# Latent attention in steps of two heads, with the rotated products on the two row halves of TensorE

## The chip, the cores and the metric

The kernel runs on one core of one Trainium2 chip. The metric is the device time of one execution in microseconds; the time before is the median of three runs.

## What is computed

Two blocks one after the other over 1024 tokens of 1024 channels. The first has a windowed attention, a gated linear recurrence and a delta-rule recurrence. The second prepends 16 meta tokens (length L = 1040) and has two layers: a pooling mixer with a mixture of experts, then latent attention with a second mixture of experts. The change touches the latent attention alone:

```python
c_kv = rmsnorm(c[..., :KV_LORA_RANK], kv_lat_norm)            # 256 wide
k_rope = apply_rope(c[..., KV_LORA_RANK:], cos, sin)           # 64 wide, one for all heads
k_nope = einsum('blr,rhd->blhd', c_kv, w_uk)                   # 8 heads of 128
v = einsum('blr,rhd->blhd', c_kv, w_uv)
q = einsum('blr,rhd->blhd', cq, w_uq)                          # nope 128 + rope 64 per head
# for each block of 128 queries, causal over all keys up to it
s = (q_nope . k_nope + q_rope . k_rope) * ATTN_SCALE
p = softmax(where(kpos <= qpos, s, NEG_INF))
o = p @ v
```

## The kernel before

All operands are fp32. A matmul written once with `mm` (line 221) stands in the profile as two MATMUL records with a weight load each; a transpose (lines 2123, 2775) stands there as one.

The latent attention (`pe_mla`, `act_mla`, `dve_mla`, lines 2732 to 2877) works on 64 tiles: 8 heads by 8 blocks of 128 queries. A tile of query block qi has 16 + 128 (qi + 1) key columns, so 144 for block 0 and 1040 for block 7. `attend(it)` gives the tile of turn `it`: heads in order, and inside a head the blocks in the order 7, 0, 6, 1, 5, 2, 4, 3 (`TURNS`). `mla_items` is the one list from which all three engines take their work, each its own share:

- d = 0, scores: TensorE multiplies the 128-wide part (`qn`, `kn`) and the rotated part into one score bank. The rotated key `kr2` is kept twice, each copy zero on one half of the partitions, so that the rotated product is a full 128-row matmul of `qrT` (two heads on the two halves of the partitions) against the copy of the head. VectorE adds the mask on the diagonal block and takes the row maximum (lines 2849 to 2856); ScalarE takes the exponential with its sum (line 2820).
- d = 1, VectorE alone: reciprocal and scaling of the probabilities in SBUF (lines 2863, 2865).
- d = 2, TensorE transposes the probabilities by 128 keys (line 2775), in groups of four to a bank; ScalarE copies the first group out (line 2828), VectorE the others (line 2872).
- d = 3, TensorE multiplies values by probabilities (128-column records at line 221), ScalarE copies the 128x128 result (line 2832).

At turn `it` every engine does d = 3 of tile it-3, d = 2 of tile it-2, d = 1 of tile it-1 and d = 0 of tile it, in this order. Ahead of them stands at most one of the 5 items that project the next head's query and key (`qk_items`; ScalarE copies at line 2808) and one of the 9 that project the next pair's values (`value_items`; copies at line 2800).

PSUM: two score banks of 1024 columns (`sc`), and a ring of four banks of 512 columns (`sd`, "side banks") that values, projections, transposes, results and the last 16 score columns of a block-7 tile (`sc2`) take in the order of `side_order`. The user of a side bank waits until the copy of the fourth user before it has been made:

```python
self._before[key] = [self._empty[keys[q - len(banks)]]] if q >= len(banks) else []
```

There are three buffers of probabilities (`Pb`), two of transposed probabilities (`PTb`). Outside this stage the first block's windowed attention (`pe_swa`, line 517) already multiplies on 64 of the 128 rows; inside one score bank it writes two heads of one row half, in the next bank two heads of the other:

```python
            hh = ORDER[2 * b + j]          # ORDER = [0, 2, 1, 3, 4, 6, 5, 7]
            pr = slice(64 * (hh % 2), 64 * (hh % 2) + 64)
            m = mm(e, pv[:, j, c0:], qT[pr, hh // 2, P * n:P * (n + 1)], kd[pr, hh // 4, k0:k0 + wd], True, True)
```

Of the kernel before, what the change touches and what calls it, by code (L numbers as in the profile page):

```python
# [10 lines left out]
ALU = mybir.AluOpType  # L11
# [3 lines left out]
P = 128  # L15
# [174 lines left out]
def build(nc, io):  # L190
    ctx = ExitStack()
    with ctx:
# [1408 lines left out]
        ckvT, kr2, qrT = take(2, L), [take(L), take(L)], take(4, T)  # L1601
# [839 lines left out]
        for d, s in turns(NS, LAT):  # L2441
# [4 lines left out]
        lat_w, lat_sq, lat_root, lat_rows, lat_rms, lat_k, lat_q, kr_zero = (  # L2446
            signal("latent_" + n) for n in ("weights", "squares", "root", "rows", "rms", "key", "query", "key_zero"))
# [3 lines left out]
        def pool_latent(e):  # L2451
            for s in range(NS):
                if s == 2:
# [61 lines left out]
        def act_latent(e):  # L2515
            for d, s in turns(NS, LAT):
# [33 lines left out]
                elif d == 5:  # L2550
# [3 lines left out]
                    e.activation(kr2[0][0:64, pos:pos + n], four(la.bank[key])[0:64, 2, 0:n], ACT.Copy, bias=0.0).then_inc(*S.up())  # L2554
                    e.activation(kr2[1][64:P, pos:pos + n], four(la.bank[key])[64:P, 2, 0:n], ACT.Copy, bias=0.0).then_inc(*la.drain(key, "S"))
# [77 lines left out]
        after_latent = la.totals + [(lat_q.sem, NT), (kr_zero.sem, 2), (lat_w.sem, 5)]  # L2633
# [14 lines left out]
        TURNS = [NT - 1 - i // 2 if i % 2 == 0 else i // 2 for i in range(NT)]  # L2648
# [8 lines left out]
        def mla_items():  # L2657

            yield from value_items(0) + qk_items(0)
            values = []  # L2660
            for it in range(NT * MH + 3):
                hh, turn = divmod(it, NT)
                if hh < MH:
                    if turn == 0:
                        nexts = qk_items(hh + 1) if hh + 1 < MH else []
                        if hh % 2 == 0 and hh // 2 + 1 < MH // 2:
                            values = value_items(hh // 2 + 1)
                    if nexts:
                        yield nexts.pop(0)
                    if values and (hh % 2 or turn >= 4):  # L2670
                        yield values.pop(0)
                for d in (3, 2, 1, 0):
                    if 0 <= it - d < NT * MH:
                        yield ("at", d, it - d)

        def attend(it):

            hh, turn = divmod(it, NT)
            qi = TURNS[turn]
# [14 lines left out]
        for item in mla_items():  # L2694
            if item[0] in ("v", "qk"):
                side_order.append((item, "S"))
            else:
                _, d, it = item
                hh, qi, _, _, _, parts = attend(it)
                if d == 0:  # L2700
# [16 lines left out]
        def last_scores(hh):  # L2717
            return sc.full(("sc", NT * hh + NT - 1))
# [12 lines left out]

        def pe_mla(e):
            wait_all(e, after_latent)
            for item in mla_items():
                if item[0] == "v":
                    _, pair, s = item
                    pos, n = SLOT[s]
                    wait_all(e, sd.free(item))
                    for k in range(2):
                        m = mm(e, sd.bank[item][0:n, 0:2 * VH], ckvT[:, k, pos:pos + n], w_uv[:, k, 2 * VH * pair:2 * VH * (pair + 1)],  # L2740
                               k == 0, k == 1)
                    m.then_inc(*sd.fill(item))
                    continue
                if item[0] == "qk":
                    _, hh, i = item
                    what, c0, c1 = PROJ[i]
                    w_, src, nk = (w_uq, cqT, 3) if what == "q" else (w_uk, ckvT, 2)
                    wait_all(e, sd.free(item))
                    for k in range(nk):
                        m = mm(e, sd.bank[item][:, 0:c1 - c0], w_[:, k, P * hh:P * (hh + 1)], src[:, k, c0:c1], k == 0, k == nk - 1)  # L2750
                    m.then_inc(*sd.fill(item))
                    continue
                _, d, it = item
                hh, qi, pos, n, kc, parts = attend(it)
                mine = slice(P * qi, P * qi + P)
                pb, ptb = Pb[it % 3], PTb[it % 2]
                if d == 0:
                    if it % NT == 0:
                        e.wait_ge(*sd.empty(("qk", hh, len(PROJ) - 1)))
# [390 lines left out]
```

## Time and profile before

| | |
|---|---|
| median of 3 runs | 2169.54 us (2168.1 to 2173.68) |
| profiled execution | 2170.03 us, of which its span 2168.3 us |
| TensorE matmul busy | 1961.4 us (90%) |
| VectorE busy | 809.5 us (37%) |
| ScalarE busy | 531.4 us (25%) |
| latent attention stage | from 1280.3 to 1642.6 us of the span |

Read it from the stage, not from the whole: the busy time of each engine in the stretches of the stage, then what TensorE waited for in it, then the groups of matmuls by shape. PE is TensorE's matmuls, PEld its weight loads, DVE VectorE, ACT ScalarE, POOL GpSimd. The granted clock (PEclk) is 1.00 at 2.4 GHz and 0.50 at 1.2 GHz.

### The profile page before, as it was taken

The numbers are of one execution on the slowest core, as the hardware profiler recorded it, in microseconds if no ns is written. First come the engines' busy times: TensorE is split into PE (matmuls) and PEld (weight loads), VectorE is DVE, ScalarE is ACT, GpSimd is POOL, SyncE is SP. The second block draws the span as 40 slices with busy tenths as digits, with TensorE's granted clock in tenths as the row PEclk, the third lists the DMA queues.
The fourth block names the chain that finished last, engine by engine and source line by source line (L and its number), as shares of the span: only waits on it lengthen the run. The fifth ranks groups of instructions, "written<-read, shape, count | busy, mean of one in ns | idle before, by whom it ended". The sixth has DMA issues, their size and how long they took to land. (4 is left out here: it accounts for less than half of the span.)

```text
span 2168.3 us, 28117 instructions
## 1 busy us (share of the span) xinstructions
PE 1961.4 (90%) x10975; PEld 1146.7 (53%) x10975; DVE 809.5 (37%) x1863; ACT 531.4 (25%) x1290; POOL 189.3 (9%) x283
## 2 busy tenths in 40 slices
PE   8999999889997958999976999999999985999990
PEld 4545554478543944444434656777675553444440
DVE  1114556766353452111115534434352124111115
ACT  1003233433111311111122433333331110111112
POOL 0000002001162201000002000000000000000003
PEclk9999999889998967999998999999999986999995
DMA  3500100020021146999984000000010026999987
GB/s 136 213 34 11 39 20 4 1 81 4 2 98 44 49 204 245 404 423 425 424 368 158 23 1 1 1 1 1 1 78 23 29 81 278 379 426 423 425 354 263
DMA packets 51388, 334.66 MB, mean 154 GB/s; under 512 B 6832, under 2 KB 7152, under 8 KB 33200
## 3 DMA queue, kind: packets, MB, share of 16 engines
q1 hardware_dynamic: 39376, 289.63, 32.9%
q0 software_dynamic: 11872, 43.13, 5.5%
q8 instruction: 92, 1.51, 0.3%
q14 instruction: 48, 0.39, 0.0%
HBM read 285.48 MB, written 47.25 MB: 153 GB/s over the span
## 5 line engine op out<-in xcount | busy, mean ns | idle before, releaser
L221 PE MATMUL psum<-arena 128*128 128x512 f32 (+12 forms) x9584 | 1817.1, 384 | 117.5 <-DVE arena L2052 26.7
L221 PEld LDWEIGHTS psum<-arena 128*128 128x128 f32 (+3 forms) x9584 | 994.5, 169 | 887.3 <-issue 774.8
L2162 DVE TENSOR_TENSOR arena<-psum,arena 128x256 f32<-128x256 f32 x50 | 21.2, 425 | 429.5 <-ACT arena L2212 429.5
L1541 ACT ACTIVATE arena<-arena 128x1024 f32<-128x1024 f32 x43 | 45.4, 1056 | 255.1 <-DVE arena L2907 105.6
L2248 POOL DMA_INDIRECT arena<-xn_rows,arena x50 | 47.3, 945 | 672.4 <-PE psum L2123 447.9
L2212 ACT ACTIVATE arena<-psum 128x256 f32<-128x256 f32 x50 | 19.3, 385 | 327.6 <-PE psum L221 327.6
L2820 ACT ACTIVATE arena<-psum,arena 128x1024 f32<-128x1024 f32 (+8 forms) x72 | 50.2, 699 | 188.6 <-DVE arena L2856 188.6
L1242 ACT ACTIVATE arena<-psum 128x256 f32<-128x256 f32 (+3 forms) x128 | 44.0, 356 | 103.3 <-PE psum L221 92.2
L2205 ACT ACTIVATE arena<-psum 128x512 f32<-128x512 f32 x50 | 29.9, 597 | 148.0 <-PE psum L221 148.0
L2123 PE MATMUL psum<-arena 128*128 128x128 f32 x400 | 53.7, 279 | 10.0 <-DMA arena<-xn_rows,arena 10.0
L2849 DVE TENSOR_TENSOR psum<-psum,arena 128x128 f32<-128x128 f32 (+2 forms) x72 | 20.3, 283 | 103.5 <-PE psum L221 103.2
L2356 DVE SCALAR_TENSOR_TENSOR arena<-arena 128x1024 f32<-128x1024 f32 (+1 forms) x34 | 43.6, 1281 | 35.0 <-DMA arena<-expert_rows,arena 33.3
L2235 DVE COPY arena<-psum 128x512 f32<-128x512 f32 x50 | 34.6, 692 | 54.0 <-PE psum L221 54.0
L2193 ACT ACTIVATE arena<-psum 128x512 f32<-128x512 f32 x50 | 29.9, 598 | 93.2 <-PE psum L2123 93.2
L2123 PEld LDWEIGHTS psum<-arena 128*128 128x128 f32 x400 | 46.6, 145 | 11.4 <-DMA arena<-xn_rows,arena 10.3
L2362 POOL DMA_INDIRECT arena<-expert_rows,arena x34 | 35.4, 1042 | 187.4 <-issue 130.0
L2851 DVE TENSOR_REDUCE arena<-psum 128x1 f32<-128x1024 f32 (+8 forms) x72 | 50.8, 706 | 2.5
L2872 DVE COPY arena<-psum 128x512 f32<-128x512 f32 (+3 forms) x48 | 22.8, 490 | 76.0 <-PE psum L2775 75.9
L2775 PE MATMUL psum<-arena 128*128 128x128 f32 x352 | 48.9, 273 | 0.0
L384 ACT ACTIVATE arena<-psum 128x512 f32<-128x512 f32 (+1 forms) x26 | 15.5, 597 | 128.5 <-PE psum L221 128.5
L2907 DVE TENSOR_TENSOR arena<-arena,psum 128x512 f32<-128x512 f32 x16 | 11.0, 688 | 84.3 <-PE psum L221 84.3
L398 DVE TENSOR_TENSOR arena<-psum,arena 128x512 f32<-128x512 f32 x16 | 10.9, 689 | 84.3 <-ACT arena L379 84.0
(304 smaller groups left out, 1303.4 us busy)
## 6 DMA issues: line engine op xcount, KB each, us to landing
arena<-in_w_exp SPq DMA_DIRECT2D x64, 2048.0 KB, 20.0
arena<-in_w_exp SPq DMA_DIRECT2D x64, 1024.0 KB, 19.9
expert_rows<-arena SPq DMA_DIRECT2D x66, 512.0 KB, 15.3
arena<-in_x SPq DMA_DIRECT2D x16, 512.0 KB, 4.1
xn_rows<-arena SPq DMA_DIRECT2D x16, 512.0 KB, 2.6
arena<-in_w_out SPq DMA_DIRECT2D x8, 512.0 KB, 7.7
arena<-in_w_o SPq DMA_DIRECT2D x1, 4096.0 KB, 13.1
out<-arena SPq DMA_DIRECT2D x8, 512.0 KB, 5.6
```

What stands on the lines that cost most here:

```text
L221: return e.matmul(out, lhsT, rhs, start=start, stop=stop, skip_group_check=True)
L1242: e.activation(dst, src, ACT.Copy, bias=0.0).then_inc(*ring.drain((i, name), "S"))
L1541: return e.activation(junk, h[:, s, :], ACT.Square, accum_out=sq_sum[:, s:s + 1])
L2123: m = e.transpose(four(ring.bank[key])[:, k, :], xe[:, P * (4 * hf + k):P * (4 * hf + k + 1)], ident)
L2193: e.activation(y.xt[b % 2][:, 4:8, :], four(y.ex.bank[key]), ACT.Copy, bias=0.0).then_inc(*y.ex.drain(key, "S"))
L2235: e.tensor_copy(y.y[b % 3][:, half_cols(0)], y.ex.bank[key]).then_inc(*y.ex.drain(key, "V"))
L2248: e.indirect_dma_start(out=xe, out_offset=None, in_=xn_dram[:, :], in_offset=bass.IndirectOffsetOnAxis(idx.bitcast(I32)[:, block:block + 1 ...
L2356: e.scalar_tensor_tensor(out=h[0:n, s, :], in0=c[j][0:n, :], scalar=gates[0:n, s, j:j + 1], in1=h[0:n, s, :], op0=ALU.mult, op1=ALU.add).t ...
L2362: e.indirect_dma_start(out=c[j][0:n, :], out_offset=None, in_=y_dram[:, :], in_offset=bass.IndirectOffsetOnAxis(dest.bitcast(I32)[0:n, s, ...
L2775: m = e.transpose(four(sd.bank[key])[:, j, :], pb[:, kp:kp + P], ident)
L2820: e.activation(pb[0:n, p0:p1], part_bank(key).bank[key][0:n, 0:p1 - p0], ACT.Exp, bias=mx[0:n, 0:1], scale=SCALE, accum_out=rsu[0:n, u:u + ...
L2851: e.tensor_reduce(mx[0:n, u:u + 1], bk[0:n, 0:p1 - p0], AX.X, ALU.max).then_inc(*V.up())
```

## The change

Two tiles, the same query block of the two heads of a pair, are now one step; there are 32 steps. The blocks go up (0 to 7) in pairs 0 and 2 and down (7 to 0) in pairs 1 and 3. In a step TensorE does, in this order: the rotated products of both tiles, head 0 on partitions 0 to 63 and head 1 on 64 to 127, in turn by chunks of 512 key columns; the 128-wide products of the first tile, then of the second; the transposes of both tiles of the step before; the projections that fall due (`fillers`); the value products of both tiles of the step before. The key's rotated part `kr2` is one array without zeros, which takes two memsets off GpSimd and one ScalarE copy off each of 9 slots of the stage ahead. Both heads of the next pair are projected in the last step of a pair (10 items), its values in the steps that `VALUES_AT` gives. Both score banks belong to one step. ScalarE's order is exponential A, copy of the transposes of A of the step before, exponential B, copy of B; where a tile has 1040 keys (`apart`), both exponentials come first. VectorE's is maximum A, copies of A, maximum B, copies of B, then the scaling of both. The functions for single items (`pe_head_item`, `act_head_item`, `dve_max`, `dve_probs`) hold what stood in the loops before.

```diff
-        ckvT, kr2, qrT = take(2, L), [take(L), take(L)], take(4, T)
+        ckvT, kr2, qrT = take(2, L), take(L), take(4, T)
...
-                    e.memset(kr2[0][64:P, :], 0.0).then_inc(*kr_zero.up())
-                    e.memset(kr2[1][0:64, :], 0.0).then_inc(*kr_zero.up())
...
-                    e.activation(kr2[0][0:64, pos:pos + n], four(la.bank[key])[0:64, 2, 0:n], ACT.Copy, bias=0.0).then_inc(*S.up())
-                    e.activation(kr2[1][64:P, pos:pos + n], four(la.bank[key])[64:P, 2, 0:n], ACT.Copy, bias=0.0).then_inc(*la.drain(key, "S"))
+                    e.activation(kr2[:, pos:pos + n], four(la.bank[key])[:, 2, 0:n], ACT.Copy, bias=0.0).then_inc(*la.drain(key, "S"))
...
-        TURNS = [NT - 1 - i // 2 if i % 2 == 0 else i // 2 for i in range(NT)]
...
-        def mla_items():
...
+        STEPS = NT * MH // 2
+        VALUES_AT = [(0, 2, 2, 2, 2, 1, 0, 0), (0, 0, 0, 1, 2, 2, 2, 2)]
+
+        def fillers(t):
+
+
+            pair, turn = divmod(t, NT)
+            if t >= STEPS or pair + 1 >= MH // 2:
+                return []
+            done, now = sum(VALUES_AT[pair % 2][:turn]), VALUES_AT[pair % 2][turn]
+            heads = qk_items(2 * pair + 2) + qk_items(2 * pair + 3) if turn == NT - 1 else []
+            return heads + value_items(pair + 1)[done:done + now]
+
+        def first_items():
+            return value_items(0) + qk_items(0) + qk_items(1)
 
         def attend(it):
 
-            hh, turn = divmod(it, NT)
-            qi = TURNS[turn]
+            t, u = divmod(it, 2)
+            pair, turn = divmod(t, NT)
+            hh, qi = 2 * pair + u, turn if pair % 2 == 0 else NT - 1 - turn
             pos, n = SLOT[qi]
...
+        side_order += [(item, "S") for item in first_items()]
+        for t in range(STEPS + 1):
+            if t < STEPS:
+                for it in (2 * t, 2 * t + 1):
                     score_order.append((("sc", it), "S"))
-                    side_order += [(key, "S") for key, _, _ in parts[1:]]
-                elif d == 2:
-                    side_order += [(("tr", it, j0), "V" if j0 else "S") for j0, _ in key_groups(qi)]
-                elif d == 3:
-                    side_order.append((("pv", it), "S"))
+                    side_order += [(key, "S") for key, _, _ in attend(it)[5][1:]]
+            if t:
+                for it in (2 * t - 2, 2 * t - 1):
+                    side_order += [(("tr", it, j0), "V" if j0 else "S") for j0, _ in key_groups(attend(it)[1])]
+            side_order += [(item, "S") for item in fillers(t)]
+            if t:
+                side_order += [(("pv", it), "S") for it in (2 * t - 2, 2 * t - 1)]
...
+        def pe_pair_scores(e, t):
+            two = [(u, 2 * t + u) for u in range(2)]
+            hh, qi, pos, n, kc, parts = attend(2 * t)
+            mine = slice(P * qi, P * qi + P)
+            for u, it in two:
+                if t % NT == 0:
+                    e.wait_ge(*sd.empty(("qk", hh + u, len(PROJ) - 1)))
+                for key, _, _ in attend(it)[5]:
+                    wait_all(e, part_bank(key).free(key))
+
+            for x, (_, p0, p1) in enumerate(parts):
+                for c0 in range(p0, p1, 512):
+                    c1 = min(p1, c0 + 512)
+                    for u, it in two:
+                        key, rows = attend(it)[5][x][0], HALVES[u]
+                        mm(e, part_bank(key).bank[key][0:n, c0 - p0:c1 - p0], qrT[rows, hh // 2, mine], kr2[rows, c0:c1], True, False)
+            for u, it in two:
+                for key, p0, p1 in attend(it)[5]:
+                    for c0 in range(p0, p1, 512):
+                        c1 = min(p1, c0 + 512)
+                        m = mm(e, part_bank(key).bank[key][0:n, c0 - p0:c1 - p0], qn[u][:, mine], kn[u][:, c0:c1], False, True)
+                    m.then_inc(*part_bank(key).fill(key))
+
+        def pe_turned(e, it):
+            e.wait_ge(*att_probs.at(it + 1))
+            for j0, ks_ in key_groups(attend(it)[1]):
+                key = ("tr", it, j0)
+                wait_all(e, sd.free(key))
+                for j, kp in enumerate(ks_):
+                    m = e.transpose(four(sd.bank[key])[:, j, :], Pb[it % 3][:, kp:kp + P], ident)
+                m.then_inc(*sd.fill(key))
+
+        def pe_values(e, it):
+            hh, qi, pos, n, kc, parts = attend(it)
+            key = ("pv", it)
+            for j0, _ in key_groups(qi):
+                e.wait_ge(*sd.empty(("tr", it, j0)))
+            if it % (2 * NT) == 0:
+                e.wait_ge(*sd.empty(("v", hh // 2, NS - 1)))
+            wait_all(e, sd.free(key))
+            vh = VH * (hh % 2)
+            for j, ks in enumerate([NT] + list(range(qi + 1))):
+                m = mm(e, sd.bank[key][:, 0:n], vv[hh // 2 % 2][:, ks, vh:vh + VH], PTb[it % 2][:, j, :], j == 0, j == qi + 1)
+            m.then_inc(*sd.fill(key))
+
         def pe_mla(e):
             wait_all(e, after_latent)
...
+            for item in first_items():
+                pe_head_item(e, item)
+            for t in range(STEPS + 1):
+                if t < STEPS:
+                    pe_pair_scores(e, t)
+                if t:
+                    pe_turned(e, 2 * t - 2)
+                    pe_turned(e, 2 * t - 1)
+                for item in fillers(t):
+                    pe_head_item(e, item)
+                if t:
+                    pe_values(e, 2 * t - 2)
+                    pe_values(e, 2 * t - 1)
+
...
+        def act_exp(e, it):
+            _, _, _, n, _, parts = attend(it)
+            pb, (mx, rsu, _) = Pb[it % 3], sm[it % 4]
+            e.wait_ge(*att_max.at(it + 1))
+            if it >= 3:
+                e.wait_ge(*sd.full(("tr", it - 3, key_groups(attend(it - 3)[1])[-1][0])))
+            for u, (key, p0, p1) in enumerate(parts):
+                e.activation(pb[0:n, p0:p1], part_bank(key).bank[key][0:n, 0:p1 - p0], ACT.Exp, bias=mx[0:n, 0:1], scale=SCALE,
+                             accum_out=rsu[0:n, u:u + 1]).then_inc(*part_bank(key).drain(key, "S"))
+
+        def act_turned(e, it):
+            key = ("tr", it, 0)
+            few = min(4, attend(it)[1] + 2)
+            e.wait_ge(*sd.full(key))
+            if it >= 2:
+                e.wait_ge(*sd.full(("pv", it - 2)))
+            e.activation(PTb[it % 2][:, 0:few, :], four(sd.bank[key])[:, 0:few, :], ACT.Copy, bias=0.0).then_inc(*sd.drain(key, "S"))
 
         def act_mla(e):
...
+            for item in first_items():
+                act_head_item(e, item)
+            for t in range(STEPS + 1):
+
+                apart = t < STEPS and len(attend(2 * t)[5]) > 1
+                if t < STEPS:
+                    act_exp(e, 2 * t)
+                if t and not apart:
+                    act_turned(e, 2 * t - 2)
+                if t < STEPS:
+                    act_exp(e, 2 * t + 1)
+                if t and apart:
+                    act_turned(e, 2 * t - 2)
+                if t:
+                    act_turned(e, 2 * t - 1)
+                for item in fillers(t):
+                    act_head_item(e, item)
+                if t:
+                    for it in (2 * t - 2, 2 * t - 1):
+                        hh, qi, _, n, _, _ = attend(it)
+                        key = ("pv", it)
+                        e.wait_ge(*sd.full(key))
+                        e.activation(oT[:, hh, P * qi:P * qi + P], sd.bank[key][:, 0:n], ACT.Copy, bias=0.0).then_inc(*sd.drain(key, "S"))
+
...
+        def dve_turned(e, it):
+            for j0, ks_ in key_groups(attend(it)[1])[1:]:
+                key = ("tr", it, j0)
+                e.wait_ge(*sd.full(key))
+                if it >= 2:
+                    e.wait_ge(*sd.full(("pv", it - 2)))
+                e.tensor_copy(PTb[it % 2][:, j0:j0 + len(ks_), :], four(sd.bank[key])[:, 0:len(ks_), :]).then_inc(*sd.drain(key, "V"))
 
         def dve_mla(e):
...
+            for t in range(STEPS + 1):
+                for u in range(2):
+                    if t < STEPS:
+                        dve_max(e, 2 * t + u)
+                    if t:
+                        dve_turned(e, 2 * t - 2 + u)
+                if t < STEPS:
+                    dve_probs(e, 2 * t)
+                    dve_probs(e, 2 * t + 1)
```

## Rows read from the trace of the kernel before

**Rows 1.** The page, part 1: busy time of each engine.
```profile
PE 1961.4 (90%) x10975; PEld 1146.7 (53%) x10975; DVE 809.5 (37%) x1863; ACT 531.4 (25%) x1290; POOL 189.3 (9%) x283
```

**Rows 2.** Busy time by stretch of the span: us, then each engine, clock, DMA.
```profile
1277.00:1645.00 368.00, 361.22 (x1852) 254.98 (x1851) 148.95 (x415) 133.73 (x351) 1.84 (x9) 1.00 0.03 13
...
1636.60:1642.60 6.00, 3.53 (x27) 3.13 (x28) 1.36 (x4) 2.21 (x7) 0.13 (x1) 1.00 0.01 3
```

**Rows 3.** Waits of TensorE from 1303 to 1636: total us, times, longest.
```profile
PE psum L221 <- ACT arena L2828: 1.8, 2, 1.6
```

**Rows 4.** TensorE's matmuls by shape, 1277 to 1645: count, busy us, mean ns of one.
```profile
L221 PE MATMUL psum<-arena 128*128 128x512 f32 x358 | 166.3, 596 | 0.8 <-ACT arena L2832 0.8
L221 PE MATMUL psum<-arena 128*128 128x128 f32 x704 | 90.0, 276 | 3.5 <-ACT arena L2828 3.5
L2775 PE MATMUL psum<-arena 128*128 128x128 f32 x352 | 48.9, 273 | 0.0
```

**Rows 5.** Timeline of matmuls around a change to row halves: start us, us, count.
```profile
204.32 0.59 PE L221 MATMUL psum<-arena 128*128 128x512 f32 x1
...
204.84 0.49 PE L221 MATMUL psum<-arena 64*128 64x256 f32 x2
...
205.16 0.39 PE L221 MATMUL psum<-arena 64*128 64x256 f32 x2
```

**Rows 6.** Timeline of weight loads, 203 to 208; in brackets the pause before.
```profile
203.89 0.19 PEld L221 LDWEIGHTS psum<-arena 128*128 128x128 f32 x1 [0.24 <-issue]
204.84 1.70 PEld L221 LDWEIGHTS psum<-arena 64*128 64x128 f32 x16 [0.76 <-issue]
...
207.95 0.31 PEld L539 LDWEIGHTS psum<-arena 128*128 128x128 f32 x3 [0.17 <-issue]
```

**Rows 7.** Timeline, VectorE and ScalarE, softmax of a tile of 656 keys.
```profile
1379.50 0.30 DVE L2849 TENSOR_TENSOR psum<-psum,arena 128x128 f32<-128x128 f32 x1 [1.12 <-PE psum L221]
1379.84 0.84 DVE L2851 TENSOR_REDUCE arena<-psum 128x1 f32<-128x656 f32 x1
...
1380.90 0.81 ACT L2820 ACTIVATE arena<-psum,arena 128x656 f32<-128x656 f32 x1 [2.57 <-DVE arena L2856]
...
1381.70 0.27 ACT L2832 ACTIVATE arena<-psum 128x128 f32<-128x128 f32 x1
1381.86 0.60 ACT L2828 ACTIVATE arena<-psum 128x512 f32<-128x512 f32 x1
```

**Rows 8.** The same view: a VectorE copy of three transposes.
```profile
1377.29 0.56 DVE L2872 COPY arena<-psum 128x384 f32<-128x384 f32 x1 [0.34 <-PE psum L2775]
```

**Rows 9.** Timeline, softmax of a tile of 1040 keys.
```profile
1305.80 1.22 DVE L2851 TENSOR_REDUCE arena<-psum 128x1 f32<-128x1024 f32 x1
...
1307.74 1.11 ACT L2820 ACTIVATE arena<-psum,arena 128x1024 f32<-128x1024 f32 x1 [3.89 <-DVE arena L2856]
...
1309.09 0.59 ACT L2808 ACTIVATE arena<-psum 128x512 f32<-128x512 f32 x1
```

**Rows 10.** Timeline around the one pause of TensorE inside the stage.
```profile
1608.49 0.66 PE L221 MATMUL psum<-arena 128*128 128x144 f32 x4
...
1608.62 1.11 ACT L2820 ACTIVATE arena<-psum,arena 128x1024 f32<-128x1024 f32 x1 [4.62 <-DVE arena L2856]
...
1610.13 0.60 ACT L2828 ACTIVATE arena<-psum 128x512 f32<-128x512 f32 x1
...
1610.79 1.38 PE L221 MATMUL psum<-arena 128*128 128x128 f32 x10 [1.64 <-ACT arena L2828]
```

**Rows 11.** Stretches with a pause of TensorE and right behind one: clock after POOL.
```profile
397.00:400.80 3.80, 0.33 (x2) 0.01 (x1) 3.80 (x5) 0.00 (x0) 0.00 (x0) 0.97 0.00 0
400.80:404.00 3.20, 3.20 (x4) 1.50 (x5) 1.73 (x3) 0.00 (x0) 0.00 (x0) 0.50 0.00 0
...
1609.00:1610.80 1.80, 0.16 (x3) 0.01 (x1) 0.55 (x3) 1.74 (x6) 0.00 (x0) 1.00 0.00 0
1610.80:1614.20 3.40, 3.40 (x22) 2.76 (x23) 2.29 (x8) 1.13 (x4) 0.00 (x0) 1.00 0.00 0
```

More of the change, by code:

```diff
@@ L2445, in build @@
         la = Banks(banks, *layers[0].ex.rest(), order)
-        lat_w, lat_sq, lat_root, lat_rows, lat_rms, lat_k, lat_q, kr_zero = (
-            signal("latent_" + n) for n in ("weights", "squares", "root", "rows", "rms", "key", "query", "key_zero"))
+        lat_w, lat_sq, lat_root, lat_rows, lat_rms, lat_k, lat_q = (
+            signal("latent_" + n) for n in ("weights", "squares", "root", "rows", "rms", "key", "query"))
         C_PARTS = [[(1, 0, KVL + ROPE)] if s == NT else [(0, KVL + ROPE, NC), (1, 0, KVL + ROPE)] for s in range(NS)]
@@ L2730, in sp_mla, with pe_head_item @@
             e.dma_start(w_o, io["w_o"]).then_inc(d_wo.sem, 16)
+        def pe_head_item(e, item):
+            wait_all(e, sd.free(item))
+            if item[0] == "v":
+                _, pair, s = item
+                pos, n = SLOT[s]
+                for k in range(2):
+                    m = mm(e, sd.bank[item][0:n, 0:2 * VH], ckvT[:, k, pos:pos + n], w_uv[:, k, 2 * VH * pair:2 * VH * (pair + 1)],
+                           k == 0, k == 1)
+            else:
+                _, hh, i = item
+                what, c0, c1 = PROJ[i]
+                w_, src, nk = (w_uq, cqT, 3) if what == "q" else (w_uk, ckvT, 2)
+                for k in range(nk):
+                    m = mm(e, sd.bank[item][:, 0:c1 - c0], w_[:, k, P * hh:P * (hh + 1)], src[:, k, c0:c1], k == 0, k == nk - 1)
+            m.then_inc(*sd.fill(item))
@@ new lines, in act_head_item @@
+        def act_head_item(e, item):
+            e.wait_ge(*sd.full(item))
+            if item[0] == "v":
+                _, pair, s = item
+                n = SLOT[s][1]
+                if pair >= 2 and s == 0:
+                    e.wait_ge(*sd.full(("pv", NT * 2 * (pair - 1) - 1)))
+                if pair < 2 and s == NT:
+                    e.wait_ge(*vv_zero.at(pair + 1))
+                e.activation(vv[pair % 2][0:n, s, :], sd.bank[item][0:n, 0:2 * VH], ACT.Copy, bias=0.0).then_inc(*sd.drain(item, "S"))
+            else:
+                _, hh, i = item
+                what, c0, c1 = PROJ[i]
+                if hh >= 2 and i == 0:
+                    e.wait_ge(*last_scores(hh - 2))
+                e.activation((qn if what == "q" else kn)[hh % 2][:, c0:c1], sd.bank[item][:, 0:c1 - c0], ACT.Copy,
+                             bias=0.0).then_inc(*sd.drain(item, "S"))
@@ new lines, in dve_probs @@
+        def dve_probs(e, it):
+            _, _, _, n, kc, parts = attend(it)
+            pb, (mx, rsu, rdn) = Pb[it % 3], sm[it % 4]
+            for key, _, _ in parts:
+                e.wait_ge(*part_bank(key).empty(key))
+            if len(parts) > 1:
+                e.tensor_tensor(rsu[0:n, 0:1], rsu[0:n, 0:1], rsu[0:n, 1:2], ALU.add).then_inc(*V.up())
+                e.wait_ge(*V.last())
+            e.reciprocal(rdn[0:n, :], rsu[0:n, 0:1]).then_inc(*V.up())
+            e.wait_ge(*V.last())
+            e.tensor_scalar(pb[0:n, 0:kc], pb[0:n, 0:kc], rdn[0:n, :], None, ALU.mult).then_inc(*att_probs.up())
```

176 lines of the change are left out of this document (18 added, 158 removed).

## The prediction

> **What bounds the kernel now.** I read the page first: TensorE is busy 90% of the span, the others under 40% [rows 1]. An average says nothing of this stage, so I took the stretches: from 1277 to 1645 TensorE is busy 361.2 of 368 us at clock 1.00, VectorE 149 and ScalarE 134 [rows 2]. Between 1303 and 1636 it waited 1.8 us in all [rows 3]; the stage ends with 2.5 us of pauses [rows 2]. So TensorE sets the stage's time. Work taken off it counts in full, and so does every new wait: the reader is to see that the 219 us in which VectorE is free don't help where TensorE waits for the end of a chain.
>
> **Rotated products.** A 512-column record ends 0.60 us after its start, but its weight load stands 0.19 + 0.24 = 0.43 after the one before [rows 4, 6]: 0.43 is the price. Shorter ones by their columns: 0.34 for 400, 0.23 for 272, 0.12 for 144, and 0.11 for 128 and for 16, which waits for its weights. Per head the eight blocks need 12 records of 512 columns and 4 each of 400, 272, 144 and 16: 12 x 0.43 + 4 x (0.34 + 0.23 + 0.12 + 0.11) = 8.4 us of rotated product, 66.8 over 8 heads. On row halves two heads run at once: in the windowed attention 16 weight loads of 256-column records take 1.70 us, about 0.10 each, against 0.21 for one alone, and two records start together [rows 5, 6]. That halves it: **-33.4 us**. The lower bound of the gain is below, with the rivals.
>
> **Changing the row mode.** The last full record starts at 204.32 and would give way at 204.75. The first half-row records stand at 204.84 but last 0.49, where the next last 0.39, so they really begin at 204.94: 0.20 us lost [rows 5]. On the way back the next full load comes 0.17 after the last one and hides behind nothing: again about 0.2 [rows 6]. A step changes twice, and neither change has a wait beside it, as value products precede the scores and the full products follow the rotated ones: 32 x 0.4 = **+12.8**; 6 if every second change hid behind a wait.
>
> The Trainium skill, TensorEngine Tiling, Key Properties, says that a change of the tiling mode drains the engine. The rows show 0.2 us for it; by the same page's "up to 2x" alone, the sum would be 12.8 lower.
>
> **New waits.** Before, a tile's softmax has one to two whole turns of cover. Now TensorE goes from scores to transposes and values of the step before, and those need copies that stand on ScalarE behind exponential A and, for B, behind exponential B, which needs maximum B, which stands on VectorE behind the copies of A. I walk a step from zero, the moment TensorE leaves the last score product. Lags: the product of B reaches VectorE at 0.20 (0.17 of pipeline [rows 4] and the signal), that of A earlier by the length of B's. Mask and maximum take 1.40 to the exponential's start at 656 keys; the reduction grows by (1.22 - 0.84) / 368 = 1.0 ns a column; at 1040 keys it is 0.32 + 1.94 = 2.26 [rows 7, 9]. ScalarE is free for its next work 0.80 after the start at 656, 1.35 at 1040 [rows 7, 9]. Its copy takes 0.60, and TensorE starts some 0.15 behind it (1610.73 to 1610.79, and a first record 0.1 late) [rows 10]. Transposes cost 0.11 each, a value record 0.11 with two per key block [rows 4]. VectorE copies 0.56 for three blocks [rows 8], 0.7 for four, 0.3 for one.
>
> Block 6 behind block 5, no projections: B's 128-wide product is 1.53, so A reaches VectorE at -1.33; maximum to 0.33; exponential to 1.34; copy to 1.94; value A can start at 2.09. The 14 transposes end at 1.53: wait 0.56. VectorE takes the second group of A at 0.97 (it must be transposed) until 1.53, maximum B to 3.22, exponential to 4.23, copy to 4.83, value B from 4.98, where value A ends at 3.65: wait 1.33. Step: 1.9.
>
> Block 7 behind block 7: the four side banks decide. Both `sc2` and the first two groups of A fill them. Third group of A needs `sc2` of A free: maximum A to 0.52, exponential to 1.98. VectorE copies it until 2.64, only then maximum B to 4.9, exponential to 6.36; then B's first group, and its second when ScalarE has copied A's first (7.0). Transposes end at 7.6, value A at 9.6, value B at 11.6. The work in this is 18 x 0.11 + 36 x 0.11 = 5.97: wait 5.65, of it 4.2 in one piece. Block 7 behind 6 in the same way: 4.4, of it 3.05 in one piece.
>
> The others by the same walk (blocks in order of time):
> - pairs 0 and 2, up, blocks 0 to 7: 1.7 (2.2 in pair 0, where nothing is left to do behind the first step), 0.15, 0, 0, 1.05, 0.95, 1.9, 4.4: 10.65 and 10.15
> - pair 1, down, 7 to 0: 5.65, 1.6, 1.4, 0.55, 0.8, 0.9, 0, 0: 10.9
> - pair 3, down, with no projections to fill: 5.65, 1.6, 1.4, 1.35, 1.25, 1.3, 1.2, 1.4: 15.15
> - behind the last step, transposes, copies and values of block 0: 1.5.
>
> Sum 48.3. Off go the pauses of before, 1.64 [rows 10] and 2.5: **+44.2**. The pause that is there already shows the mechanism: at 1609 TensorE had nothing to do and waited for a copy that ScalarE could make only behind the exponential of a block 7 [rows 10]. The walk may be off by a quarter: 33 to 56.
>
> **Clock.** Behind a pause of 1.64 the granted clock stayed 1.00 (2.4 GHz); behind one of 3.5 us it was 0.50 (1.2 GHz) for 3.2 us [rows 11]. Four steps with block 7 hold a pause of 3.05 or 4.2, nearest to the second row: each then loses half of 3.2: **+6.4**. Bounds: 0, and 16 more if ten of the steps with 1.2 to 1.9 in pieces did it too.
>
> **The rest at nothing.** The 9 ScalarE copies and two memsets that go were beside TensorE's work. The projection items are the same, 30 of the 40 now in the last steps of three pairs: ScalarE's copies (0.6) stay ahead of products of 1.7 or 2.6 us. If that cover went, each would cost a copy's 0.6. The load of `w_o` is issued behind the last projection, 8 steps before its use. No DMA joins the stage.
>
> **Sum.** -33.4 + 12.8 + 44.2 + 6.4 = +30.0. The profiled execution took 2170.03 us, 0.5 over the median, so I leave it at that: 2200 us.
>
> **Rivals.**
> 1. The forecast: 2200, chance 0.6. For it: the copy behind the exponential is written in ScalarE's order, and rows 10 show its price.
> 2. Faster: TensorE doesn't wait in steps of blocks 0 to 6 and little in those of block 7. The chain would have to be shorter than the rows make it, by the second tile's maximum not queuing behind the copies of the first. With no waits: -33.4 + 12.8 - 4.2 = -24.8, so 2145. It decides once all new waits are under 24.8 us, half of my walk. Chance 0.13.
> 3. No change: waits only at the four steps of block 7, where the banks force them: 20.1 + 6.4 added to 2145 is 2172. Chance 0.1.
> 4. Clock falls in ten further steps: 2216. For it: their pauses come in two pieces close together; against: 1.64 alone did nothing [rows 11]. Chance 0.1.
> 5. Row halves overlap only between neighbours in program order. Then of two 2-record products in turn the first record of a step and the last run alone: one record more per step, 0.12 + 0.23 + 0.34 + 5 x 0.43 = 2.8 a pair, 11.3 in all: 2211. Against: the windowed attention writes two products of one half before two of the other, and yet records start in twos at 0.10 each [rows 5, 6]. Chance 0.07.
>
> The Trainium skill, TensorE: Matmul & The Clock Gate, Part 3, says that matmuls start and end strictly in program order; by it rival 5 would come. The trace speaks against it, as said.
>
> **How the numbers follow.** Faster by over 0.3% (about what a measurement here can tell from no change) is rival 2, 0.13; within 0.3% is rival 3, 0.1; slower are the rest, 0.77. The forecast's own range takes the walk a quarter either way and the clock at 0: 2183 to 2212. The whole range reaches down to rival 3 and up to rival 4: 2168 to 2218.
>
> **What would show it.** Right: in the profile after, records 64*128 with 512 columns spaced 0.21 or so; TensorE idle behind ScalarE's line of `act_turned` in most steps, 40 to 55 us in all, the longest 3 to 4 us in four steps of block 7, with clock 0.50 behind them; the stage some 390 us long. Wrong: a stage of 340 us with TensorE busy throughout (rival 2), or row-half records at 0.3 (rival 5). The forecast is wrong too if VectorE takes maximum B before A's copies.

## The result, and the profile after

| | before | after |
|---|---|---|
| median | 2169.9 us | 2196.35 us (2191.74 to 2199.9) |
| ratio | 1 | 1.0125, 95% interval 1.0101 to 1.0148 |
| profiled execution | 2170.03 us | 2199.9 us |
| latent attention stage | 1280.3 to 1642.6: 362.3 us | 1282.6 to 1673.9: 391.3 us |

The change makes the kernel 26 us slower. A second measurement, `e0_after` below, gave 1.0106, 21 us. From here on "the stage" runs from TensorE's first product of the attention to the first product of the output projection; in the profile after these are

```profile
1282.61 5.65 PE L221 MATMUL psum<-arena 128*128 128x256 f32 x18 [0.84 <-PE psum L2469]
...
1673.91 0.67 PE L221 MATMUL psum<-arena 128*128 128x512 f32 x1 [0.78 <-ACT arena L2862]
```

(timeline of TensorE: start, us, work, count, in brackets the pause ahead). The stage grew by 29.0 us, the profiled execution by 29.9; the rest of the kernel is the same.

The page's first part hardly shows it. Against [rows 1]:

```profile
PE 1957.8 (89%) x10975; PEld 1134.0 (52%) x10975; DVE 805.0 (37%) x1863; ACT 529.8 (24%) x1281; POOL 186.0 (8%) x281
```

The count of matmul records is the same, as it must be: two heads on the halves need as many records as two on full rows. They overlap, and that is where busy time goes. The stretches, to be read against [rows 2, 11] (us, then PE, PEld, DVE, ACT, POOL, granted clock, DMA):

```profile
1282.60:1673.90 391.30, 355.72 (x1840) 244.47 (x1841) 141.87 (x400) 133.22 (x349) 1.12 (x5) 0.96 0.03 12
1312.10:1314.30 2.20, 0.09 (x3) 0.11 (x2) 1.86 (x9) 0.94 (x4) 0.00 (x0) 0.71 0.00 0
1314.30:1319.80 5.50, 5.50 (x16) 3.95 (x17) 2.97 (x11) 1.70 (x6) 0.00 (x0) 0.50 0.00 0
1374.10:1378.60 4.50, 0.73 (x6) 0.43 (x5) 2.68 (x7) 2.38 (x9) 0.00 (x0) 0.92 0.00 0
1378.60:1384.70 6.10, 6.10 (x11) 3.00 (x12) 2.67 (x7) 0.91 (x2) 0.00 (x0) 0.50 0.00 0
1415.40:1418.80 3.40, 2.72 (x13) 2.75 (x14) 0.74 (x2) 1.62 (x6) 0.00 (x0) 0.50 0.00 0
1569.00:1572.40 3.40, 3.18 (x7) 1.92 (x8) 1.91 (x6) 1.14 (x4) 0.00 (x0) 0.50 0.00 0
1603.20:1609.90 6.70, 4.64 (x22) 4.67 (x23) 2.87 (x11) 2.54 (x6) 0.00 (x0) 0.50 0.00 0
```

TensorE is busy 355.7 of 391.3 us, where nearly nothing was free; its clock, 1.00 before, is 0.96 in the mean, with five falls to 0.50 behind pauses. In them it worked 5.50 + 6.10 + 2.72 + 3.18 + 4.64 = 22.1 us; at twice the clock that is half the time, so the falls cost some 11 us, an estimate. (A short fall at the very start of the stage stands in both kernels.) What it waited for from 1300 on, against the one line of [rows 3] (who waited <- for whom: total us, times, longest):

```profile
PE psum L2770 <- ACT arena L2827: 17.4, 8, 4.1
PE psum L221 <- ACT arena L2836: 13.7, 25, 1.0
PE psum L221 <- ACT arena L2827: 2.1, 1, 2.1
PE psum L2770 <- ACT arena L2836: 0.8, 2, 0.4
PE psum L221 <- ACT arena L2862: 0.8, 1, 0.8
PE psum L221 <- ACT arena L2817: 0.5, 1, 0.5
```

L2836 is `act_turned`, the copy of the transposes; L2827 is `act_exp`, the exponential, which frees the score banks and, in the steps of block 7, the side banks that hold the last 16 score columns. 38 waits in 32 steps, 35.3 us, all on ScalarE. They are of two kinds. In 27 waits, 14.5 us, TensorE needs a copy of the transposes. In 8 waits, 17.4 us, it is transposes in the four steps of block 7 that wait for an exponential to free their side bank. (The 2.1 us stand behind the first step, whose exponentials hold both score banks.) By shape, against [rows 4]:

```profile
L221 PE MATMUL psum<-arena 128*128 128x512 f32 x259 | 125.9, 620 | 0.0
...
L2770 PE MATMUL psum<-arena 128*128 128x128 f32 x352 | 49.4, 287 | 18.2 <-ACT arena L2827 17.4 <-ACT arena L2836 0.8
...
L221 PE MATMUL psum<-arena 64*128 64x512 f32 x96 | 26.0, 632 | 0.0
```

96 half-row records of 512 columns took 26.0 us, 0.27 each with the tails of each group; full ones of before, counted in the same way, took 0.46 (166.3 us for 358 [rows 4]). The weight loads show the cadence (timeline of weight loads, one step of block 7):

```profile
1367.71 0.19 PEld L221 LDWEIGHTS psum<-arena 64*128 64x128 f32 x2 [0.24 <-issue]
1368.14 0.19 PEld L221 LDWEIGHTS psum<-arena 64*128 64x128 f32 x2 [0.23 <-issue]
```

Two loads, one per head, every 0.43 us: two records in the time of one.

Now a long step, block 7 behind block 6 (timeline, three engines):

```profile
1373.12 1.07 PE L2770 MATMUL psum<-arena 128*128 128x128 f32 x8
...
1373.50 1.11 ACT L2827 ACTIVATE arena<-psum,arena 128x1024 f32<-128x1024 f32 x1 [5.94 <-DVE arena L2879]
...
1374.23 0.69 DVE L2899 COPY arena<-psum 128x512 f32<-128x512 f32 x1 [0.77 <-PE psum L2770]
...
1375.10 0.63 PE L2770 MATMUL psum<-arena 128*128 128x128 f32 x4 [0.91 <-ACT arena L2827]
...
1375.14 1.23 DVE L2874 TENSOR_REDUCE arena<-psum 128x1 f32<-128x1024 f32 x1
...
1377.08 1.11 ACT L2827 ACTIVATE arena<-psum,arena 128x1024 f32<-128x1024 f32 x1 [2.12 <-DVE arena L2879]
...
1378.43 1.08 ACT L2836 ACTIVATE arena<-psum 128x512 f32<-128x512 f32 x2
1378.59 1.12 PE L2770 MATMUL psum<-arena 128*128 128x128 f32 x4 [2.86 <-ACT arena L2827]
```

The eight transposes of the first head end; the first group of the second waits for exponential A. VectorE sat idle until 1374.23 for the transposes of A, copied them, and only then began maximum B (1375.14 is its reduction); exponential B started at 1377.08, and its last columns freed the bank for the second group at 1378.59. Behind it the four records and the projections ran at half the clock. The step that the prediction walked first, block 6 behind block 5, with its pauses of 0.39 and 0.87:

```profile
1362.75 1.80 PE L221 MATMUL psum<-arena 128*128 128x128 f32 x14 [0.39 <-ACT arena L2836]
1365.42 1.83 PE L221 MATMUL psum<-arena 128*128 128x128 f32 x14 [0.87 <-ACT arena L2836]
```

A pause in brackets begins at the end of the last record, 0.17 us after the next could have started, and the first record behind it is some 0.1 late; the walk counts both, so 0.27 must be added to each: 0.66 and 1.14 here, 1.8 in all, against 1.9 walked; 1.18 and 3.13 above, 4.3 against 4.4.

### The profile page after: what moved, and what is told of

It is laid out like the page before. It is cut to its first block and busy times, and to the rows that moved or that the text cites. A ratio compares the mean times of both kernels' runs of the same rounds, so it can differ in the third digit from the quotient of the medians.

```text
span 2197.9 us, 28136 instructions
## 1 busy us (share of the span) xinstructions
PE 1957.8 (89%) x10975; PEld 1134.0 (52%) x10975; DVE 805.0 (37%) x1863; ACT 529.8 (24%) x1281; POOL 186.0 (8%) x281
## 5 line engine op out<-in xcount | busy, mean ns | idle before, releaser
L221 PE MATMUL psum<-arena 64*64 64x64 f32 (+14 forms) x9584 | 1801.2, 385 | 134.5 <-DVE arena L2052 26.7
L221 PEld LDWEIGHTS psum<-arena 128*128 128x128 f32 (+3 forms) x9584 | 975.1, 168 | 908.4 <-issue 780.8
L2872 DVE TENSOR_TENSOR psum<-psum,arena 128x128 f32<-128x128 f32 (+1 forms) x72 | 20.1, 279 | 212.7 <-PE psum L221 212.7
L2827 ACT ACTIVATE arena<-psum,arena 128x1024 f32<-128x1024 f32 (+7 forms) x72 | 50.2, 698 | 139.0 <-DVE arena L2879 136.0
L2770 PE MATMUL psum<-arena 128*128 128x128 f32 x352 | 49.4, 287 | 18.2 <-ACT arena L2827 17.4
L2205 ACT ACTIVATE arena<-psum 128x512 f32<-128x512 f32 x50 | 29.9, 597 | 148.0 <-PE psum L221 148.0
L2770 PEld LDWEIGHTS psum<-arena 128*128 128x128 f32 x352 | 42.9, 150 | 24.3 <-issue 12.5
L2123 PEld LDWEIGHTS psum<-arena 128*128 128x128 f32 x400 | 46.6, 145 | 11.3 <-DMA arena<-xn_rows,arena 10.3
L2193 ACT ACTIVATE arena<-psum 128x512 f32<-128x512 f32 x50 | 29.9, 597 | 93.2 <-PE psum L2123 93.2
L2874 DVE TENSOR_REDUCE arena<-psum 128x1 f32<-128x1024 f32 (+7 forms) x72 | 50.8, 706 | 2.5
L384 ACT ACTIVATE arena<-psum 128x512 f32<-128x512 f32 (+1 forms) x26 | 15.5, 597 | 128.6 <-PE psum L221 128.6
```

Of the source, the lines that this page charges most:

```text
L221: return e.matmul(out, lhsT, rhs, start=start, stop=stop, skip_group_check=True)
L2123: m = e.transpose(four(ring.bank[key])[:, k, :], xe[:, P * (4 * hf + k):P * (4 * hf + k + 1)], ident)
L2193: e.activation(y.xt[b % 2][:, 4:8, :], four(y.ex.bank[key]), ACT.Copy, bias=0.0).then_inc(*y.ex.drain(key, "S"))
L2770: m = e.transpose(four(sd.bank[key])[:, j, :], Pb[it % 3][:, kp:kp + P], ident)
L2827: e.activation(pb[0:n, p0:p1], part_bank(key).bank[key][0:n, 0:p1 - p0], ACT.Exp, bias=mx[0:n, 0:1], scale=SCALE, accum_out=rsu[0:n, u:u + ...
L2874: e.tensor_reduce(mx[0:n, u:u + 1], bk[0:n, 0:p1 - p0], AX.X, ALU.max).then_inc(*V.up())
```

## The experiments

All stage times are from the first product of the attention to the first of the output projection in the profiled execution. They tell more than whole times, as outside the stage the profiled spans of these kernels differ by up to 16 us among themselves.

| run | what it is | stage, us | median, us | ratio to before (95%) |
|---|---|---|---|---|
| before | | 362.3 | 2170 to 2172 | 1 |
| after | the change | 391.3 | 2196.35 | 1.0125 (1.0101 to 1.0148) |
| e0_after | the change again | 391.5 | 2193.41 | 1.0106 (1.0067 to 1.0144) |
| e1_full_rows | rotated products on full rows | 412.8 | 2217.44 | 1.0192 (1.0158 to 1.0227) |
| e2_half_rows_alone | before, with half rows and no partner | 386.3 | 2197.71 | 1.0101 (1.0066 to 1.0135) |
| e3_max_first | both maxima ahead of the copies | 375.8 | 2187.16 | 1.0067 (1.0046 to 1.0088) |
| e4_values_later | maxima first, values two steps behind | 355.0 | 2162.23 | 0.9962 (0.9941 to 0.9983) |
| e5_copies_last | copies behind both exponentials | 450.6 | 2252.96 | 1.0377 (1.0347 to 1.0407) |
| e6_first_values_behind | e4, first values behind the first scores | 348.1 | 2157.21 | 0.9936 (0.9915 to 0.9957) |
| e7_halves_apart | one head's rotated products, then the other's | 395.5 | 2205.4 | 1.0169 (1.0141 to 1.0198) |

**e0_after.** The changed kernel on the chip of the next three.

> The changed kernel again, as the neighbour of the next three on one chip. Theory (new waits of TensorE behind ScalarE's copies, less the halved rotated products): 2190 to 2200 us, about 1.0125 times the kernel before. If the loss came from a disturbance of the first measurement, it would be at or under 1.005.

2193.41 us, stage 391.5, and the same six lines of waits to the tenth. The loss is real and it is in the stage: 29.2 us there, 21 by the medians.

**e1_full_rows.** Are the row halves worth what was taken for them? (The edit also brings the two zero-padded copies of the key back, ahead of the stage.)

```diff
-                        mm(e, ..., qrT[rows, hh // 2, mine], kr2[rows, c0:c1], True, False)
+                        mm(e, ..., qrT[:, hh // 2, mine], kr2[u][:, c0:c1], True, False)
```

> The changed kernel with only the rotated products put back on all 128 rows (two zero-padded copies of the rotated key); steps, orders and waits stay. Theory: the row halves save 33.4 us of products and cost 12.8 us of mode changes, so this is 20.6 slower than the changed kernel, about 2217. Rival 'halves overlap only between neighbours in program order': they saved 11.3 less, so this is only 9 slower, 2206. Rival 'the row halves are the loss itself' (mode changes dearer than the products saved): this is faster than the changed kernel.

2217.44 us; the stage is 21.4 us longer than in the changed kernel. TensorE's waits are untouched:

```profile
PE psum L2774 <- ACT arena L2831: 17.4, 8, 4.1
PE psum L221 <- ACT arena L2840: 13.7, 25, 1.0
PE psum L221 <- ACT arena L2831: 2.1, 1, 2.1
```

(The lines are shifted by four; three of the six are shown, the others are the same too.) So the halves are a net gain of 21, and the loss is not theirs. Both rivals fall.

**e2_half_rows_alone.** What does a change of the row mode cost by itself?

```diff
-                            mm(e, o, qn[hh % 2][:, mine], kn[hh % 2][:, c0:c1], True, False)
-                            m = mm(e, o, qrT[:, hh // 2, mine], kr2[hh % 2][:, c0:c1], False, True)
+                            mm(e, o, qrT[rows, hh // 2, mine], kr2[hh % 2][rows, c0:c1], True, False)
+                    ...
+                            m = mm(e, o, qn[hh % 2][:, mine], kn[hh % 2][:, c0:c1], False, True)
```

> The kernel before in its own order of tiles, with each tile's rotated product moved ahead of its full product and put on the 64 rows of its head. No second head runs beside it, so nothing is saved and two changes of the row mode are paid per tile, 128 in all. Theory (0.20 us a change): 2170 + 25.6 = 2195. Rival 'a change costs nothing where weights can be loaded ahead': 2170. Rival 'a change costs 0.1': 2183.

2197.71 us; the stage grew by 24.0 us over before. 128 changes: 0.19 us each at most. Some 1.4 of the 24.0 are the clock: at the start of the stage it stood at 0.50 over 6.2 us of work, and over 3.4 in the kernel before, by where it happened to fall; that leaves 0.18 each. Nothing was saved, as its products by shape show:

```profile
L221 PE MATMUL psum<-arena 64*128 64x512 f32 x96 | 51.8, 632 | 0.0
```

The same 96 records that take 26.0 us in pairs take 51.8 alone. A product on 64 rows is no cheaper than one on 128; only a partner makes it so. With 64 changes the changed kernel pays 11.3 to 12.0 if they cost the same there, and e1 then gives the halving as 21.4 + 12.0 = 33.4 us, or 0.7 less.

**e3_max_first.** Does the second tile's chain queue behind VectorE's copies?

```diff
-                for u in range(2):
-                    if t < STEPS:
-                        dve_max(e, 2 * t + u)
-                    if t:
-                        dve_turned(e, 2 * t - 2 + u)
+                if t < STEPS:
+                    dve_max(e, 2 * t)
+                    dve_max(e, 2 * t + 1)
+                if t:
+                    dve_turned(e, 2 * t - 2)
+                    dve_turned(e, 2 * t - 1)
```

> The changed kernel with one order altered: VectorE takes both maxima of a step before it copies the transposes of the step before. Theory (the second tile's chain queues behind those copies): by the same walk the waits shrink by 2.65 us in pairs 0 and 2 each, 2.95 in pair 1 and 3.65 in pair 3, 12 in all, and the pause of 3.05 us in two steps falls to 1.75, which spares a fall of the clock of 1.6 us each: 12 to 15 faster than the changed kernel, about 2182. Rival 'the waits are ScalarE's own order alone': no change, 2196.

The stage fell by 15.5 us to 375.8. By the medians the kernel is only 6 to 9 faster than the changed one, less than the 12 to 15 expected. The rest of the kernel was 7 us longer in its profile than in that of e0_after; why is not shown. The waits:

```profile
PE psum L2770 <- ACT arena L2827: 10.1, 8, 1.9
PE psum L221 <- ACT arena L2836: 6.4, 11, 1.0
PE psum L221 <- DVE arena L2899: 4.4, 7, 0.7
```

With the first step's 2.1 us and four small waits that stayed, that is 25.1 us in 31 waits where it was 35.3 in 38, and the longest is now 2.1 where it was 4.1. A new wait came, for VectorE's copies themselves, 4.4 us. The clock was low over 16.0 us of TensorE's work behind pauses, where it was 22.1: another 3 us. The rival, that only ScalarE's order matters, falls.

**e4_values_later.** Is it the missing cover?

```diff
-        PTb = [take(NS, P) for _ in range(2)]
+        PTb = [take(NS, P) for _ in range(3)]
...
                 if t < STEPS:
                     pe_pair_scores(e, t)
-                if t:
-                    pe_turned(e, 2 * t - 2)
-                    pe_turned(e, 2 * t - 1)
+                if 0 < t <= STEPS:
+                    pe_turned(e, 2 * t - 2)
+                if t > 1:
+                    pe_values(e, 2 * t - 4)
+                    pe_values(e, 2 * t - 3)
                 for item in fillers(t):
                     pe_head_item(e, item)
-                if t:
-                    pe_values(e, 2 * t - 2)
-                    pe_values(e, 2 * t - 1)
+                if 0 < t <= STEPS:
+                    pe_turned(e, 2 * t - 1)
```

(the orders of ScalarE, VectorE and the side banks follow; VectorE takes both maxima first, then the copies of A, the scaling, the copies of B.)

> The changed kernel with the cover put back: the value products of a step are those of two steps before (three buffers of transposed probabilities), placed between the transposes of the first and of the second tile of the step before; VectorE takes both maxima first. The row halves stay. Theory (the loss is the missing cover, the row halves are a net gain of 20): TensorE waits only where the side banks force it, some 1.6 us behind block 6 and 3.1 behind block 7 in each of two block-7 steps, and at both ends, 15 us in all, with two falls of the clock at most: the stage takes 335 + 15 + 3 = 353 us against 391 in the changed kernel and 362 before; the kernel 2160 us, faster than before. Rival 'the waits only move to another bank or buffer': stage 380 or more, 2187.

Stage 355.0, kernel 2162.23 us, 0.9962 of before: faster. The waits are down from 38 to 12:

```profile
PE psum L221 <- ACT arena L2832: 8.6, 8, 2.1
PE psum L2774 <- ACT arena L2832: 1.6, 2, 0.8
```

They are those forecast: in the steps of block 7, for the exponential that frees a side bank, and at the first step and the last. Not one wait for a copy of transposes is left, where these were 27. In the four steps of block 7 the waits fell too, from 19.5 to 10.1 us (with 0.27 added to each). The row halves and steps by pairs are kept, so the time was lost by the order: values that needed copies of the same step, and transposes that needed side banks which exponentials of the same step still held. e4 changes three things at once, the order of the maxima (e3), the place of the values, and the second tile's transposes behind them; what the last two give each was not run apart.

**e5_copies_last.** The opposite of e3: a longer chain.

```diff
-                apart = t < STEPS and len(attend(2 * t)[5]) > 1
+                apart = t < STEPS
```

> The changed kernel with ScalarE's copy of the first tile's transposes behind the second tile's exponential in every step, where it stood so for blocks of 1040 keys alone. Theory (TensorE's pause is the chain score, maximum, exponential, copy): walked in the same way, the waits grow by 7.6 us in pairs 0 and 2 each, 10.4 in pair 1 and 10 in pair 3: 35 us, the stage 426 us; pauses of 2.4 to 3.5 us then stand in some ten more steps, and the clock falls behind them for 1.6 to 3.4 us of lost work each, up to 25 more: 2231 to 2256. Rival 'TensorE waits for VectorE, not for this copy': within 5 of the changed kernel.

2252.96 us, stage 450.6.

```profile
PE psum L221 <- ACT arena L2836: 43.2, 21, 3.1
PE psum L2770 <- ACT arena L2827: 17.4, 8, 4.1
PE psum L2770 <- ACT arena L2836: 7.2, 2, 3.6
```

The waits grew from 35.3 to 71.2 us, by 36 where the walk said 35; the eight for exponentials are the same to the tenth. The other 23 us of the stage fit the clock:

```profile
1300.00:1727.00 427.00, 356.11 (x1771) 251.77 (x1769) 142.01 (x400) 129.40 (x334) 0.00 (x0) 0.90 0.03 11
```

A mean of 0.90 over 427 us is some 85 us at 1.2 GHz, against some 30 in the changed kernel (0.96 over 391); half of the difference is 27. The length of a pause did not decide alone. Behind the longest of pair 3's waits for a copy the clock stayed at 1.00, though TensorE had done nothing for 3.6 us:

```profile
1658.00:1661.60 3.60, 0.03 (x1) 0.00 (x0) 1.88 (x5) 1.62 (x4) 0.00 (x0) 1.00 0.00 0
1661.60:1665.00 3.40, 3.37 (x30) 3.37 (x31) 2.42 (x6) 0.74 (x2) 0.00 (x0) 1.00 0.00 0
```

and behind the same pause of 3.6 us in pair 1 it fell to 0.50 (1441.3 to 1444.6).

**e6_first_values_behind.** What does one fall of the clock cost? In e4 the first step still holds a pause, and behind it (stretches, clock after POOL)

```profile
1308.40:1310.60 2.20, 0.09 (x3) 0.06 (x2) 1.89 (x9) 0.96 (x5) 0.00 (x0) 0.78 0.00 0
1310.60:1316.40 5.80, 5.80 (x16) 4.07 (x17) 3.01 (x12) 1.70 (x6) 0.00 (x0) 0.50 0.00 0
```

the clock was low for 5.80 us of work. The edit, on top of that of e4:

```diff
         def fillers(t):
+            if t == 0:
+                return value_items(0)
...
-            return value_items(0) + qk_items(0) + qk_items(1)
+            return qk_items(0) + qk_items(1)
```

> As e4_values_later, with the nine value projections of the first pair moved from ahead of the first scores to behind them, where TensorE paused 2.1 us for the first exponential and the clock then fell for 6.8 us. Theory (such a pause costs itself and half of the spell at 1.2 GHz behind it): 2.4 + 3.4 = 5.8 us off the stage, 349 us; the kernel 2156 us. Rival 'the fall of the clock costs nothing, or comes anyway': 2.4 off, 352.5.

The stage is 348.1 us, 6.9 less than e4 (5.8 expected); the kernel 2157.21 us, 0.9936 of before, the fastest of all. From the first score to the last step the clock is now 0.99:

```profile
1300.00:1630.00 330.00, 320.82 (x1800) 226.94 (x1798) 141.47 (x400) 130.31 (x342) 0.00 (x0) 0.99 0.03 14
```

The pause was worth 2.4 us in itself and half of 5.80, 2.9, behind it. The rest, 1.6 us, fits a fall in e4 that e6 happened not to have, half of 3.4: behind the same pause of 1.9 us, in the first block-7 step of a pair,

```profile
1397.80:1401.20 3.40, 3.40 (x19) 3.40 (x20) 1.15 (x4) 0.54 (x2) 0.00 (x0) 0.58 0.00 0
```

in e4, and in e6

```profile
1396.00:1399.40 3.40, 3.40 (x31) 3.40 (x32) 1.17 (x4) 0.56 (x2) 0.00 (x0) 1.00 0.00 0
```

**e7_halves_apart.** How far ahead does TensorE find a partner?

```diff
-            for x, (_, p0, p1) in enumerate(parts):
-                for c0 in range(p0, p1, 512):
-                    for u, it in two:
+            for u, it in two:
+                for x, (_, p0, p1) in enumerate(parts):
+                    for c0 in range(p0, p1, 512):
```

> The changed kernel with all rotated products of the first head issued ahead of all those of the second, where they took turns by chunks of 512 keys. In a step of block 7 six records of one row half then stand ahead of six of the other. Theory (TensorE starts the products of the other half past queued ones of the first): the stage stays at 391 us, 2196. Rival 'only neighbours in program order overlap, and records start in order': the overlap shrinks to one record's length a step, so the halves save 4 x 2.8 = 11 us where they saved 33: 22 slower, stage 413.

Stage 395.5, 4.1 more; kernel 2205.4 us. Far nearer to the theory than to the rival, but not the same. The weight loads of a block-7 step, six records of one head ahead of six of the other:

```profile
1368.79 0.19 PEld L221 LDWEIGHTS psum<-arena 64*128 64x128 f32 x1 [0.24 <-issue]
1369.22 1.16 PEld L221 LDWEIGHTS psum<-arena 64*128 64x128 f32 x7 [0.24 <-issue]
1370.62 0.19 PEld L221 LDWEIGHTS psum<-arena 64*128 64x128 f32 x1 [0.24 <-issue]
1371.05 0.40 PEld L221 LDWEIGHTS psum<-arena 64*128 64x128 f32 x2 [0.24 <-issue]
```

A single load at 1368.79 (and one ahead of it, merged into the row before), where the changed kernel had twos throughout, then seven that begin at 1369.22, the partner's among them: the other head started two records late, at 1369.22 where the first started at 1368.26, and finished alone. That is 0.97 us a step, 3.9 of the 4.1 us in the four steps of block 7. With four records ahead, in a step of block 5, there is no such delay:

```profile
1346.73 0.31 PEld L221 LDWEIGHTS psum<-arena 64*128 64x128 f32 x4
1347.26 0.20 PEld L221 LDWEIGHTS psum<-arena 64*128 64x128 f32 x2 [0.23 <-issue]
```

Loads come in twos from the start, as in the windowed attention [rows 5, 6].

## Why the prediction was right, and where it was off

The prediction said 2200 us and +30.0; measured were 2196.35 and +26 by the medians (+21 in the second measurement), +29.9 in the profiled execution, +29.0 in the stage. Its terms, against what the runs gave:

| term | forecast | measured | from |
|---|---|---|---|
| rotated products halved | -33.4 | -33.4 | e1 and e2: 21.4 + 12.0 |
| changes of the row mode | +12.8 | +12.0 | e2: 0.18 to 0.19 each |
| new waits less those of before | +44.2 | +40 | 35.3 + 38 x 0.27 = 45.6, less 4.3 + 5 x 0.27 = 5.6 |
| clock | +6.4 | +11 | half of 22.1 us of work in the five falls; 10.4 is left of 29.0 |

- **What bounds the stage.** Right: work taken off TensorE counts in full (e1), and so does each wait (e3, e4 and e5), with the clock on top.
- **The halving.** Right in size. Rival 5 fell: e1 lost 21.4 us and not 9, and in e7 the partner's first record started ahead of queued ones of the other half. The Trainium skill, TensorE: Matmul & The Clock Gate, Part 3, has matmuls start strictly in program order; for two row halves the measurement speaks against it, with 4.1 us more in e7 where strict order was put at 22, an estimate.
- **Mode changes.** Right, 0.18 to 0.19 against 0.20. The Trainium skill, TensorEngine Tiling, Key Properties, says that a change of the tiling mode drains the engine; the 24.0 us of e2 for 128 changes agree with a price for it, but don't show how much of a change is the drain.
- **The walk of the waits.** Right in mechanism and within a tenth in sum: 45.6 against 48.3. e5 lengthened the chain and e3 shortened it by what the same walk gives. By steps it was 4.4 and 5.65 against 4.3 and 5.5 in those of block 7, and right to 0.2 us in nearly all others; the worst were the steps of block 5 behind block 6, 1.4 against 0.95. One sign was named wrongly: the idle time was to stand behind `act_turned`, but 19.5 of the 35.3 us stand behind `act_exp`, of which 17.4 are the side banks that the same walk had found for block 7. And the 40 to 55 us in all are only reached with the 0.27 us added to each wait. The pauses of before were taken at 4.1 and are 5.6 in the same count.
- **The clock.** The term that was mis-sized. I took four falls of 3.2 us behind pauses of 3 us and more, and none behind 2.2. But it fell behind the first step's 2.1 as well (1314.3 to 1319.8 at 0.50), and two of the other four lasted 6.8 us, not 3.2 (one from 1377.9 to 1384.7, one from 1603.2 to 1610.0). The trace of the kernel before already had more than the two rows of [rows 11]. Behind 2.6 us without work:

```profile
418.40:421.00 2.60, 0.05 (x4) 0.05 (x2) 2.57 (x4) 0.00 (x0) 0.00 (x0) 1.00 0.00 0
421.00:424.40 3.40, 3.16 (x55) 3.00 (x57) 2.90 (x4) 0.93 (x3) 0.00 (x0) 0.51 0.02 5
```

  It fell there behind 2.3 us too (462.4 to 464.7). With these rows, a fall behind the first step's 2.2 us could not be put at nothing.
- **The sum** came closer than its parts by luck: the waits were 4 us too high and the clock 4 to 5 us too low. Of rival 4's ten further falls of the clock, one came, and not behind a pause in two pieces.
- **Rivals 2 and 3**, no or few waits, are refuted by the 38 waits. Nearest to what rival 2 described is e6, with a stage of 348 us and 2157 us, in an order that the changed kernel doesn't have.

## What to carry to other kernels

On an engine that sets the time, count the saved work and the cover of every chain that it will have to wait for as one sum: here 33 us of products were won and 40 of waits bought, because a step's last products needed a copy of the same step, and its transposes a bank that the same step's exponentials still held. Walking one step of each kind by the durations of the profile before, queue by queue, gave the sum of the waits to within a tenth. Then keep the distance: one more buffer and one more step between producer and consumer, with the maxima first, turned the same change from 1.0125 to 0.9962 (e4), and cover for the first step to 0.9936 (e6).

## What the runs showed of the hardware

- TensorE runs products on two row halves at once also when they don't alternate in the program: with six records of one half ahead, the other half's began two records late (e7); with four ahead they started together (e7, block 5).
- 96 records of 512 columns on 64 rows cost 26.0 us with a partner and 51.8 us without one.
- A change between full and half rows costs 0.18 to 0.19 us in the mean of both ways, where TensorE is not waiting anyway (e2).
- The granted clock fell behind a pause of 1.9 us in one kernel and stayed 1.00 behind the same pause in another (e4, e6). In e3 it fell 0.7 us behind a pause of 1.4 (1554.4), with one of 0.9 just ahead, and in e5 it stayed 1.00 behind 3.6 us (1658.0): the length of one pause did not say whether it would fall. In the stage after it fell behind 2.1 us and behind all four of 2.9 and more, for 3.4 or 6.8 us. A pause of this length on TensorE can cost more than twice itself (e6: a pause of 2.1 us was worth 2.4 and 2.9 behind it).
